# A bias row's store and shifted loads moved from ScalarE to SyncE, with new job orders

**Trace summary.** One profiled execution on the slowest core, in us unless ns is written; L12 is line 12 of the kernel. 1 busy time (PEld: TensorE's weight loads), 2 busy tenths in 40 slices (PEclk: granted clock), 3 DMA queues, 4 the chain that ended last, 5 costly groups with the idle time before them and its releaser, 6 DMA issues.

```text
span 109.9 us, 1853 instructions; the slowest of 8 cores (108.8 to 109.9 us)
## 1 busy us (share of the span) xinstructions
PE 97.0 (88%) x659; PEld 90.0 (82%) x659; DVE 82.6 (75%) x135; ACT 65.6 (60%) x143; POOL 60.7 (55%) x55
## 2 busy tenths in 40 slices
PE   4999999944999999999999999999599999999600
PEld 3799988934999999999999999999587877889500
DVE  1525648406799996999996998999997947959790
ACT  4316449029996778999999599997617056000020
POOL 1003100005899999679999999999987020005060
PEclk9999999998599999999999999999999999999997
DMA  2989999964776846655899620630024998000225
GB/s 71 236 250 308 316 348 329 328 158 89 197 209 197 221 142 206 219 183 164 251 306 277 213 82 6 222 160 3 0 43 148 251 267 252 0 0 0 94 105 183
DMA packets 6372, 19.32 MB, mean 176 GB/s; under 512 B 691, under 2 KB 1884, under 8 KB 6236
## 3 DMA queue, kind: packets, MB, share of 16 engines
q1 hardware_dynamic: 5804, 18.80, 55.4%
q10 hardware_dynamic: 560, 0.41, 2.1%
HBM read 18.15 MB, written 1.06 MB: 175 GB/s over the span
## 4 chain that ended last, share of the span: by engine, by line
PE 66%; DVE 14%; issue 6%; DMA 5%; ACT 4%; ACTq 2%; DVEq 0%
PE acc L425 32%; PE acc L546 6%; PE acc L548 6%; PE acc L547 6%; DMA scratch<-bias_row 5%; PE t_ps L409 3%; DVE w_lo L793 3%; ACTq L751 2%; DVE rest L887 2%; PE v_ps L425 2%; PE s_ps L495 2%; PE t_ps L593 2%; PE s_ps L496 2%; DVE head_stage L977 1%; ACT w_hi L607 1%
## 5 line engine op out<-in xcount | busy, mean ns | idle before, releaser
L425 PE MATMUL acc<-x_hi,w_hi 128*128 128x256 f32 (+5 forms) x136 | 38.3, 300 | 3.5 <-DVE w_lo L793 3.2
L425 PE MATMUL acc<-x_hi,w_lo 128*128 128x256 f32 (+5 forms) x136 | 37.3, 292 | 0.0
L425 PE MATMUL acc<-x_lo,w_hi 128*128 128x256 f32 (+5 forms) x136 | 37.0, 291 | 0.0
L1047 POOL TENSOR_TENSOR w_lo<-w_stage,w_hi 128x1024 fp32r<-128x1024 f32 x10 | 24.9, 2496 | 16.8 <-ACT w_hi L607 16.6
L425 PEld LDWEIGHTS acc<-x_hi,w_hi 128*128 128x128 f32 x136 | 26.5, 198 | 4.8 <-DVE w_lo L793 3.5
L607 ACT ACTIVATE w_hi<-w_stage 128x1024 fp32r<-128x1024 f32 x22 | 22.9, 1051 | 8.3 <-issue 4.6
L425 PEld LDWEIGHTS acc<-x_hi,w_lo 128*128 128x128 f32 x136 | 26.5, 196 | 0.1
L425 PEld LDWEIGHTS acc<-x_lo,w_hi 128*128 128x128 f32 x136 | 26.4, 195 | 0.0
L793 DVE TENSOR_TENSOR w_lo<-w_stage,w_hi 128x1024 fp32r<-128x1024 f32 x12 | 16.5, 1388 | 7.2 <-ACT w_hi L607 7.2
L546 PE MATMUL acc<-w_hi,mix_hi 128*128 128x512 f32 (+1 forms) x32 | 11.8, 367 | 0.0
L548 PE MATMUL acc<-w_hi,mix_lo 128*128 128x512 f32 (+1 forms) x32 | 11.7, 365 | 0.0
(11 more groups left out here) (118 smaller groups left out, 202.0 us busy)
## 6 DMA issues: line engine op xcount, KB each, us to landing
w_stage<-weights SPq DMA_DIRECT2D x22, 512.0 KB, 5.0
head_stage<-head SPq DMA_DIRECT2D x6, 448.0 KB, 9.7
head_stage<-x_rows SPq DMA_DIRECT2D x1, 1024.0 KB, 9.9
head_stage<-head SPq DMA_DIRECT2D x2, 256.0 KB, 4.7
head_stage<-ln_g SPq DMA_DIRECT2D x1, 512.0 KB, 7.4
head_stage<-ln_b SPq DMA_DIRECT2D x1, 512.0 KB, 8.4
out<-head_stage SPq DMA_DIRECT2D x1, 512.0 KB, 2.7
table_sb<-table SPq DMA_DIRECT2D x1, 390.5 KB, 13.6
```

Of the source, the lines that this page charges most:

```text
L425: return mm(to, w[:, i % RING, k * P:(k + 1) * P], x[:, k, first:], start=start, stop=stop)
L1047: tt_(out=w_lo[:, i % RING, :], in0=w_stage[:, (i - HT) % STAGES, :], in1=w_hi[:, i % RING, :].bitcast(F32), op=ALU.subtract).then_inc(w_s ...
```

**Starting point.**

| | us |
|---|---|
| time, median of 3 runs | 116.64 (112.52 to 118.46) |
| span of the profiled execution, slowest core | 109.9 |
| TensorE (PE) busy | 97.0 (88%) |
| VectorE (DVE) busy | 82.6 (75%) |
| ScalarE (ACT) busy | 65.6 (60%) |
| GpSimd (POOL) busy | 60.7 (55%) |
| DMA rate, 8 to 15 us | 325 GB/s |

**Task.**

```python
h = x @ w_in
u_pool, g_pool, q, k, v, g_attn = jnp.split(h, IN_SPLITS, axis=-1)
y_pool = multiscale_pool(u_pool, pool_w, pool_scale) * jax.nn.silu(g_pool)
y_attn = sliding_window_gqa(q, k, v, sinks, rel_bias) * jax.nn.silu(g_attn)   # reshaped to heads
y = jnp.concatenate([y_pool, y_attn], axis=-1) @ w_out
return layer_norm(DEEPNORM_ALPHA * x + y, ln_g, ln_b)
...
# in sliding_window_gqa, blocks of 128 queries against 256 keys:
bias = rel_bias.astype(jnp.float32)[t5_bucket(jnp.clip(dist, 0, None))]       # dist = qi + BLOCK - kj
scores = jnp.where(valid[None, :, None, None], scores + bias[None, None], NEG_INF)
probs = jax.nn.softmax(jnp.concatenate([scores, sink], axis=-1), axis=-1)[..., :-1]
```

**Patch.** SyncE gets two jobs that ScalarE had: `row` stores the bias row, `bias` waits for that store and issues the two shifted loads. They stand behind weights.7 in SyncE's list. The table's load moves ahead of weights.4. The job lists of all five engines are new; no arithmetic changes.

```diff
--- before.py
+++ after.py
@@ -83,42 +83,42 @@
 
 
 SYNC_ORDER = jobs("""
-    weights.4 weights.5 weights.6 table weights.7 weights.8 weights.9 weights.10 weights.11
-    weights.12 weights.13 weights.14 weights.15 weights.16 weights.17 weights.18 resid
-    weights.19 weights.20 weights.21 weights.22 weights.23 weights.25 weights.24 norm
+    table weights.4 weights.5 weights.6 weights.7 row bias weights.8 weights.9 weights.10
+    weights.11 weights.12 weights.13 resid weights.14 norm weights.15 weights.16 weights.17
+    weights.18 weights.19 weights.20 weights.22 weights.21 weights.23 weights.24 weights.25
 """)
 TENSOR_ORDER = jobs("""
-    tile.u3.0 tile.u3.1 tile.a0.0 scores.0.0 scores.0.1 tile.a0.1 scores.1.0 values tile.a1.0
-    tile.q2.0 tile.q3.0 tile.a1.1 tile.q2.1 tile.q3.1 tile.u2.0 scores.1.1 transpose.0 tile.u1.0
-    scores.2.0 tile.u2.1 scores.2.1 tile.u0.0 tile.u1.1 scores.3.0 tile.a2.0 transpose.1
-    tile.a3.0 tile.u0.1 weigh.0 scores.3.1 tile.a2.1 tile.p3.0 tile.a3.1 transpose.2 linear.3
-    tile.p2.0 tile.p3.1 weigh.1 tile.p2.1 tile.p1.0 transpose.3 tile.p1.1 linear.2 weigh.2
-    linear.1 tile.p0.0 tile.p0.1 linear.0 weigh.3
+    tile.u3.0 tile.u3.1 tile.a0.0 scores.0.0 tile.a0.1 scores.0.1 values scores.1.0 scores.1.1
+    tile.a1.0 tile.a1.1 tile.q3.0 tile.q2.0 tile.q2.1 tile.q3.1 transpose.0 tile.u2.0 tile.u2.1
+    scores.2.0 scores.2.1 tile.u0.0 scores.3.0 tile.u1.0 transpose.1 tile.a2.0 tile.u1.1 weigh.0
+    tile.u0.1 scores.3.1 tile.a2.1 transpose.2 linear.3 tile.a3.0 tile.a3.1 weigh.1 tile.p3.0
+    linear.2 tile.p3.1 tile.p2.0 tile.p2.1 transpose.3 tile.p1.0 tile.p1.1 tile.p0.0 weigh.2
+    tile.p0.1 linear.1 weigh.3 linear.0
 """)
 SCALAR_ORDER = jobs("""
-    bias split.4 split.5 take.k split.6 take.q0 take.q1 split.7 take.v split.8 split.9 take.a0
-    take.u3 split.10 maps exp.0 split.11 take.a1 values take.q2 split.12 norm.0 take.q3 pooled.3
-    split.13 high.0 split.14 exp.1 take.u2 split.15 norm.1 split.16 take.u1 double exp.2 high.1
-    split.17 split.18 take.u0 take.a2 norm.2 copy.0 split.19 high.2 take.a3 pooled.2 exp.3
-    take.p3 copy.1 norm.3 take.p2 mix.0 pooled.1 gated.3 pooled.0 tail high.3 split.20 mix.1
-    take.p1 split.21 copy.2 gated.2 take.p0 mix.2 gated.1 gated.0 split.22 copy.3 mix.3 split.23
+    split.4 split.5 maps take.k split.6 take.q0 take.q1 split.7 take.v split.8 take.a0 take.u3
+    split.9 values split.10 exp.0 take.a1 split.11 norm.0 split.12 split.13 take.q2 take.q3
+    exp.1 high.0 take.u2 norm.1 pooled.3 split.14 double split.15 high.1 exp.2 copy.0 norm.2
+    take.u1 take.u0 split.16 pooled.2 tail split.17 high.2 split.18 take.a2 take.a3 copy.1 mix.0
+    exp.3 take.p3 norm.3 take.p2 split.19 split.20 mix.1 high.3 gated.3 take.p1 pooled.1 copy.2
+    gated.2 split.21 take.p0 split.22 split.23 pooled.0 gated.1 copy.3 mix.2 gated.0 mix.3
     split.24 split.25
 """)
 VECTOR_ORDER = jobs("""
-    split.4 take.k take.q0 take.q1 constants bias.0.0 bias.0.1 merge.0 max.0 take.a0 split.9
-    split.10 maps total.0 bias.1.0 values pooled.3 take.a1 take.q2 bias.1.1 merge.1 take.q3
-    max.1 low.0 split.14 total.1 rest_high.0 bias.2.0 bias.2.1 merge.2 max.2 pooled.2 rest_low.0
-    total.2 bias.3.0 bias.3.1 low.1 rest_high.1 rest_low.1 merge.3 take.a2 pooled.1 max.3 sum.0
-    low.2 split.18 take.a3 gate.0 total.3 take.p3 pooled.0 gated.3 rest_high.2 take.p2
-    rest_low.2 sum.1 low.3 gate.1 gated.2 rest_high.3 take.p1 rest_low.3 sum.2 gate.2 gated.1
-    split.19 take.p0 split.20 gated.0 split.21 sum.3 split.22 tail gate.3 split.23 split.24
+    constants split.4 maps take.k take.q0 take.q1 bias.0.0 bias.0.1 merge.0 max.0 take.a0
+    split.9 split.10 total.0 take.a1 values bias.1.0 bias.1.1 merge.1 max.1 pooled.3 take.q2
+    take.q3 total.1 rest_high.0 bias.2.0 bias.2.1 low.0 merge.2 max.2 rest_low.0 split.14 low.1
+    total.2 rest_high.1 sum.0 pooled.2 rest_low.1 bias.3.0 bias.3.1 merge.3 gate.0 take.a2
+    take.a3 max.3 rest_high.2 low.2 total.3 sum.1 take.p3 gated.3 split.18 gate.1 pooled.1
+    rest_low.2 take.p2 split.19 low.3 gated.2 take.p1 rest_high.3 tail rest_low.3 pooled.0 sum.2
+    take.p0 split.20 gated.1 gate.2 gated.0 split.21 sum.3 gate.3 split.22 split.23 split.24
     split.25
 """)
 GPSIMD_ORDER = jobs("""
     split.5 split.6 split.7 split.8 window.3 split.11 split.12 split.13 band_high.0 window.2
-    split.15 band_low.0 split.16 band_high.1 window.1 pooled.3 band_low.1 split.17 window.0
-    pooled.2 band_high.2 band_low.2 pooled.1 mix.0 gated.3 pooled.0 band_low.3 mix.1 gated.2
-    band_high.3 gated.1 mix.2 gated.0 mix.3
+    band_low.0 pooled.3 split.15 band_low.1 band_high.1 pooled.2 split.16 window.1 mix.0
+    band_high.2 split.17 band_low.2 gated.3 window.0 pooled.1 band_low.3 band_high.3 pooled.0
+    gated.2 mix.1 gated.1 mix.2 gated.0 mix.3
 """)
 
 
@@ -375,6 +375,16 @@
                 load_head(k, slice(0, XT + HT * P), head_loaded[k])
                 if k == 2:
                     sp.dma_start(bias_parts[:, :], bias_consts).then_inc(consts_loaded, 16)
+            def store_row():
+                sp.wait_ge(row_copied, 1)
+                sp.dma_start(scratch, bias_row[:, :]).then_inc(row_stored, 16)
+
+            def load_bias():
+                sp.wait_ge(row_stored, 16)
+                for h in range(2):
+                    shifted = bass.AP(scratch.tensor, h * ROW + SUB, [[1, SUB], [2 * ROW, HEADS // 2], [1, SPAN]])
+                    sp.dma_start(bias[h * SUB:(h + 1) * SUB, :, :], shifted).then_inc(bias_loaded, 16)
+
             def load_table():
                 sp.dma_start(table_sb[:, :], table).then_inc(tables_loaded, 16)
 
@@ -388,8 +398,8 @@
                 sp.wait_ge(head_split, KT)
                 sp.dma_start(resid, x_rows).then_inc(resid_loaded, 16)
 
-            run = {"weights": load_w, "table": load_table, "norm": load_norm,
-                   "resid": load_resid}
+            run = {"weights": load_w, "table": load_table, "norm": load_norm, "resid": load_resid,
+                   "row": store_row, "bias": load_bias}
             for name, args in SYNC_ORDER:
                 run[name](*args)
             sp.wait_ge(row_done[0], 1)
@@ -730,8 +740,6 @@
                 if k == 4:
                     act.wait_ge(row_ready, 1)
                     copy(bias_row[:, :], s_ps[0:HEADS, 0, 0:ROW]).then_inc(row_copied, 1)
-                    act.wait_ge(row_copied, 1)
-                    nc.scalar.dma_start(scratch, bias_row[:, :]).then_inc(row_stored, 16)
 
             def tail():
 
@@ -744,13 +752,7 @@
                 act.wait_ge(tables_loaded, 16)
                 copy(pool_w_hi[:, :], pool_w_sb).then_inc(pool_w_high, 1)
 
-            def load_bias():
-                act.wait_ge(row_stored, 16)
-                for h in range(2):
-                    shifted = bass.AP(scratch.tensor, h * ROW + SUB, [[1, SUB], [2 * ROW, HEADS // 2], [1, SPAN]])
-                    nc.scalar.dma_start(bias[h * SUB:(h + 1) * SUB, :, :], shifted).then_inc(bias_loaded, 16)
-
-            run = {"bias": load_bias, "split": split, "take": take, "values": values, "double": double, "exp": exp, "norm": norm, "high": high, "copy": copy_low, "mix": mix,
+            run = {"split": split, "take": take, "values": values, "double": double, "exp": exp, "norm": norm, "high": high, "copy": copy_low, "mix": mix,
                    "pooled": pooled_part, "gated": gated, "maps": maps, "tail": tail}
             for name, args in SCALAR_ORDER:
                 run[name](*args)
```

**Estimate beforehand.** TensorE, busy for 88% of the span, was taken to bound the kernel. Savings of 2.9 us idle and 1.7 us low clock, less 1.0 us stalls, gave 3.6 us off 112.5: 108.9 us, range 106.8 to 113.0.

**After the run.** New time over old: 1.067, so slower.

The changed kernel is slower: 120.57 us (median of 5 runs, 119.26 to 121.89) against 117.61 us for the kernel before (5 runs, 112.52 to 118.46). Compared run for run the ratio is 1.067, 95% interval [1.057, 1.077]. The span of the profiled execution went from 109.9 to 118.6 us, and the cores now lie apart: 113.1 to 118.6 us, before 108.8 to 109.9.

What follows compares the result with a forecast made beforehand.

Steps and rivals of the forecast that it cites:

- The gap behind the head: TensorE idle 3.20 us between 20.0 and 26.3 us, until split.4; about 0.3 us was to remain, saving 2.9 us.
- The estimate of the landing: weights.4 behind the table: landing at about 20.8 us, from the head near 18 us and 910 KB at 325 GB/s.
- The low clock behind the gap: TensorE's clock of 0.81 over the 9.2 us after the gap; up to 1.7 us of lost full-speed work saved.
- The late bias and weights.8: Store and loads on SyncE behind four weight transfers: shifted rows at 29 to 30 us, about when scores.1.0 needs them.
- I allow 1 us of stalls there and in the new orders: One 1.0 us deduction for stalls at scores.1.0, awaiting biased scores, and in all the new job orders.
- The rival named in the prediction: Store lands late, rows and weights.8 3 us later than expected; TensorE waits in scores.1.0, clock falls there: about 112 us.

**Why the prediction was wrong.**

- **The forecast** was 108.9 us, 3.6 us faster than 112.5, in a range of 106.8 to 113.0, with a chance of 0.09 for a slower kernel. Measured: 120.57 us, ratio to the kernel before 1.067 [1.057, 1.077].
- **The main cause** is the new job orders, above all their last part, ahead of the output projection. With the new orders alone, and the store and loads back on ScalarE, the kernel took 119.97 us against 112.88 (1.065); with the move alone in the old orders it took 113.43 us against 112.88 (1.003).
- **The gap behind the head (TensorE idle until the first streamed weight was split; 2.9 us to be saved): right.** On the slowest core TensorE is busy for 6.07 of the 6.30 us from 20.0 to 26.3 us, before 3.10. Its first streamed tile starts at 22.93 us instead of 26.29. The estimate of the landing adds 390.5 and 512 KB to 910; it is 902.5, which leaves the 20.8 us as they are.
- **The low clock behind the gap (up to 1.7 us to be saved): right on six cores, wrong on the slowest.** From 26.3 to 35.5 us the clock was 0.81 to 0.87 on seven of eight cores before. After, it was 1.00 on six and still 0.81 on two, one of them the slowest, although on all eight a wait of 1.8 to 2.8 us for the PSUM bank of the head tile k took the place of the gap. On the slowest core that wait was 2.4 us: VectorE did the split of the pooling maps first, 2.47 us beside a GpSimd operation. With only the move made, the clock was 1.00 on five cores and 0.84 to 0.93 on three.
- **The late bias and weights.8, the first transfer behind the loads (allowed for within 1 us): the term was too small.** SyncE waited 8.2 us for the store and issued weights.8 at 26.28 us, no earlier than before (26.26). In the kernel with the old orders and only the move, ScalarE idled 5.09 us for weights.8, TensorE got new waits of 1.6, 1.5 and 1.1 us, and the time was 1.003 times that of before [0.997, 1.008]. The move's whole expected gain was lost.
- **The step that failed most was "I allow 1 us of stalls there and in the new orders".** It gave the new orders no price of their own, and past the first tiles no row stood behind it. In place of at most 1 us the new orders alone cost 7.1 us by the medians, a ratio of 1.065 [1.058, 1.072].
- **Most of the loss is the late part of the orders.** With the jobs of about the last 15 us ahead of the output projection back in the old order the ratio fell from 1.067 to 1.026 [1.018, 1.034]. With only that part new in the kernel before it was 1.070 [1.063, 1.077]; that kernel has two more waits, 0.9 and 1.5 us, where old and new lists meet. From the last transpose to the end of the output projection all cores took 30.8 to 31.0 us before and 35.8 to 37.4 after, 1.1 us of which is moved work; with the late part old again they took 30.7 to 30.8. From 84 to 94 us, early in the output projection, the clock was 1.00 on every core before, 0.69 to 0.94 after, and 1.00 again with the late part old. Core 4 shows how it comes about. TensorE's weigh.3 (probabilities times values of the last block) needs the PSUM bank of weigh.2, which VectorE's sum.2 (L910, high part plus low part) frees. VectorE's timeline in the changed kernel (start us, us, [idle before]):

```profile
77.61 1.10 DVE L889 TENSOR_TENSOR rest<-pt_hi,table_sb 64x512 fp32r<-64x512 f32 x1
78.74 0.76 DVE L998 SCALAR_TENSOR_TENSOR tail_lo<-head_stage,tail_hi 128x256 fp32r<-128x256 f32 x1
79.53 1.02 DVE L889 TENSOR_TENSOR rest<-pt_lo,table_sb 64x512 fp32r<-64x512 f32 x1
80.59 0.43 DVE L926 SCALAR_TENSOR_TENSOR head_stage<-win_a,u_ext 128x256 f32<-128x256 f32 x1
80.93 0.84 DVE L910 TENSOR_TENSOR av_sum<-v_ps,av_low 64x256 f32<-64x256 f32 x2
```

and TensorE's:

```profile
81.83 0.39 PE L535 MATMUL v_ps<-band_hi,v 128*128 128x256 f32 x1 [2.54 <-DVE av_sum L910]
...
84.62 0.77 PE L556 MATMUL acc<-w_hi,mix_hi 128*128 128x512 f32 x1 [0.69 <-POOL mix_lo L1085]
```

ScalarE's copy that the sum needs was done at 78.1 us; the sum started at 80.9 us, behind the tail, a rest part and a pooled part. In the old order a whole tile (2.9 us) and two linear maps lay between the two weigh steps, where the new one has half a tile and one map, and the idle time was 1.3 us at full clock. Now 2.54 and 0.69 us of idle time are followed by 12 matmuls that take 84.62 to 89.76 us, 5.1 us; at the 0.234 us apart of later ones they would take 2.8 us. The half clock costs 2.3 us, nearly as much as the wait.
- **The rest, 2.6%, goes with what stayed new then,** mostly the early part of the lists: SyncE's list and the move were new too, but the move alone cost nothing, and two large loads put back to their old places in SyncE's list brought no gain. There TensorE waited up to 3.0 us for the queries of the third scores. It strikes cores unequally: in the changed kernel the slowest core had a clock of 0.66 from 50 to 60 us and five cores had 1.00; with the late part old again, seven cores had spans of 109.4 to 111.8 us and one, which waited 3.0 us, 114.0, and the slowest core is the time.
- **The rival named in the prediction** (SyncE's queue late, TensorE waiting in scores.1.0, 112 us) was the right story for the move alone: there TensorE waited 1.5 to 3.1 us for VectorE to add the bias to the scores, and nothing was gained. In the changed kernel TensorE had no such wait on any core, and the rival was not the strongest way to a slower kernel.

The loss in the late stretch was shown by undoing it. How it divides among the four lists was not: moving `sum.2` ahead in VectorE's list brought the wait from 2.3 to 2.7 us down to between 1.2 and 1.6 us and gave 2.0 us to the next step, the late stretch stayed at 35.5 to 36.8 us, and the ratio was 1.053; moving a weigh step ahead in TensorE's left the wait and gave 1.044. Why these two were faster than 1.067 at all stays open.

**What to carry to other kernels.**

A diff that moves one wait and also reorders every engine's list is two changes; price the lists separately, by finding for each producer and consumer how much other work lies between them, above all just before a stage that runs without slack. Idle time moved from one place to another is not saved, and a wait counts with the clock behind it: here 3.2 us of wait brought 2.3 us of half clock. A wait taken off a compute engine and put on the engine that issues the weight stream stops the stream instead: here for 8.2 us.

**What the runs showed of the hardware.**

- The clock. Behind some waits the granted clock fell by half and behind others it did not: a lone wait of 1.3 us at 78 us in the kernel before left it at 1.00, while with the late part of the lists new in the kernel before two waits of 2.26 and 1.29 us within 5 us left matmuls of 512 columns 0.43 us apart instead of 0.23 for some 5 us. The length of the wait does not decide alone: in the changed kernel all eight cores waited 1.8 to 2.8 us for k, and the clock of 26.3 to 35.5 us was 0.81 on two and 1.00 on six. The Trainium skill, "TensorE: Matmul & The Clock Gate", section "What's actually happening", says that throttled is the default state and activity releases it; the trace agrees in this, that the matmuls behind the two waits ran 0.43 us apart first and 0.23 us apart after some 5 us of work without a wait.
- VectorE's operations beside GpSimd's. The split of the pooling maps, 128x512, took 0.70 us where it started ahead of a GpSimd split and 2.47 us where it started 0.48 us behind one; `half_scale`, an operation on 128x4 elements, took 2.38 us beside GpSimd's splits in the kernel before and 0.17 us in the changed kernel, where GpSimd was idle.
- The small store. 12 KB took 5.73 us to land from ScalarE's queue and held SyncE for 7.7 to 9.2 us on the eight cores when it was issued on SyncE's queue behind the table and four transfers of 512 KB.
